# Value blocks moved behind the first norm's sums, eight staging tiles, an earlier bias load and a later residual scaling in a decoder layer on eight cores

## The diff under test

Four value blocks (2 to 5) leave the loop over `wo` and `wk`, where only 0 and 1 stay (after rounds 4 and 6); block 2 stands before the norm's ones-matmuls and blocks 3 to 7 behind them. The loads and ScalarE's copies follow the same order, so that ten tiles of values are copied between the norm's statistics and its first cast. There are eight staging tiles instead of four; the new ones use semaphores that the pooling part used before (renamed `row0` to `row3`). The bias tile gets memory of its own and is loaded with the first parameters; ScalarE waits for the state's store before the gate instead. The second norm's residual scaling runs as two chunks in each of rounds 2 to 9. The waits of VectorE and ScalarE for the conv stores go; SyncE's at the end stays.

```diff
+        self.BG = self.sb("BGLU", [128, 8], F32, o); o += 32
...
-        self.BG = self.a2_tile("BGLU", [128, 8], F32)
...
-        self.STG = [self.sb("STG%d" % i, [128, 256], F32, OFF_BT + 31232 + 1024 * i) for i in range(4)]
+        self.STG = [self.sb("STG%d" % i, [128, 256], F32, OFF_BT + (31232 if i < 4 else 13568) + 1024 * i) for i in range(8)]
...
         sp.e.dma_start(out=self.DSK, in_=self.dsk_d).then_inc(*sp.dma("dsk", 0))
+        sp.e.dma_start(out=self.BG, in_=self.bglu_d).then_inc(*sp.dma("bglu", 0))
...
     def act_glu(self, en):
         en.wait_ge("bglu", 0)
+        en.wait_ge("sssm", 0)
...
         sp.wait_ge("ztr", (7, 1))
-        sp.e.dma_start(out=self.BG, in_=self.bglu_d).then_inc(*sp.dma("bglu", 0))
...
-    RING = ([(t, j) for i in range(8) for t, j in (("wo", i), ("wk", i), ("wv", i - 2)) if j >= 0] + [("wv", 6), ("wv", 7)]
-            + [("wq", i) for i in range(8)])
-    KV = [n for i in range(8) for n in (2 * i, 2 * i + 1, 12 + 2 * i, 13 + 2 * i) if i >= 2 or n < 4] + [28, 29, 30, 31]
+    RING = ([("wo", 0), ("wk", 0), ("wo", 1), ("wk", 1), ("wo", 2), ("wk", 2), ("wo", 3), ("wk", 3), ("wo", 4), ("wk", 4), ("wv", 0),
+             ("wo", 5), ("wk", 5), ("wo", 6), ("wk", 6), ("wv", 1), ("wo", 7), ("wk", 7)]
+            + [("wv", i) for i in range(2, 8)] + [("wq", i) for i in range(8)])
+    KV = list(range(10)) + [16, 17] + list(range(10, 14)) + [18, 19, 14, 15] + list(range(20, 32))
...
+    def stg(self, k):
+        return "stg%d" % (k % 8) if k % 8 < 4 else "row%d" % (k % 4)
+
     def act_kv(self, en, n):
...
-        if k >= 4:
-            en.wait_ge("stg%d" % (k % 4), k - 4)
-        copy(en, self.STG[k % 4], self.bank_of["kv", n][:, 0:256]).then_inc(*en.sig("kvA", n))
+        if k >= 8:
+            en.wait_ge(self.stg(k), ("stg", k - 8))
+        copy(en, self.STG[k % 8], self.bank_of["kv", n][:, 0:256]).then_inc(*en.sig("kvA", n))
...
         for i in range(8):
             self.pe_ring_chunks(pe, "wo", i, self.ABT, "res")
             self.pe_keys(pe, i)
-            if i >= 2:
-                self.pe_values(pe, i - 2)
-        self.pe_values(pe, 6)
+            if i in (4, 6):
+                self.pe_values(pe, i // 2 - 2)
+        self.pe_values(pe, 2)
         self.pe_ln(pe, "1")
-        self.pe_values(pe, 7)
+        for i in range(3, 8):
+            self.pe_values(pe, i)
...
             self.act_kv(en, 2 * i)
             self.act_kv(en, 2 * i + 1)
-            if i >= 2:
-                self.act_kv(en, 12 + 2 * i)
-                self.act_kv(en, 13 + 2 * i)
-        self.act_kv(en, 28)
-        self.act_kv(en, 29)
+            if i in (4, 6):
+                self.act_kv(en, 12 + i)
+                self.act_kv(en, 13 + i)
+        self.act_kv(en, 20)
+        self.act_kv(en, 21)
         self.act_ln_stats(en, "1")
-        self.act_kv(en, 30)
-        self.act_kv(en, 31)
+        for n in range(22, 32):
+            self.act_kv(en, n)
...
     def dve_ffn(self, dve):
...
-        dve.wait_ge("scv", 0)
-        dve.wait_ge("pcv", 0)
...
             self.act_ffn_chunk(en, f)
-            if f < KC:
-                self.act_ln_scale(en, "2", f)
+            if 2 <= f < 10:
+                self.act_ln_scale(en, "2", 2 * f - 4)
+                self.act_ln_scale(en, "2", 2 * f - 3)
...
         self.act_ffn(en)
-        en.wait_ge("scv", 0)
-        en.wait_ge("pcv", 0)
         en.wait_ge("actg", FC - 1)
```

More of the change, by code:

```diff
@@ L528, in sp_u_pool @@
                 sp.wait_ge("pt", m - 2)
-                sp.wait_ge("spool%d" % (m % 2), m - 2)
+                sp.wait_ge("row%d" % (2 + m % 2), m - 2)
             else:
                 sp.wait_ge("ezero", 0)
-            sp.e.dma_start(out=es0[:, 0:15], in_=self.poolT[m]).then_inc(*sp.dma("es%d" % (m % 2), m))
+            sp.e.dma_start(out=es0[:, 0:15], in_=self.poolT[m]).then_inc(*sp.dma("row%d" % (m % 2), m))
             if m == 1:
                 self.sp_uus(sp)
-            sp.wait_ge("es%d" % (m % 2), m)
+            sp.wait_ge("row%d" % (m % 2), m)
             sp.wait_ge("upD", m)
-            sp.e.dma_start(out=self.s_pool[m], in_=es0[:, 4:19]).then_inc(*sp.dma("spool%d" % (m % 2), m))
+            sp.e.dma_start(out=self.s_pool[m], in_=es0[:, 4:19]).then_inc(*sp.dma("row%d" % (2 + m % 2), m))
             if m == 5:
@@ L575, in dve_u_pool @@
             if m >= 2:
-                dve.wait_ge("spool%d" % b0, m - 2)
+                dve.wait_ge("row%d" % (2 + b0), m - 2)
             copy(dve, e0[:, :, 0:2], pc[:, 0:32].rearrange("p (s k) -> p s k", k=2))
@@ L580, in dve_u_pool @@
             dve.wait_ge("upA", m)
-            dve.wait_ge("es%d" % b0, m)
+            dve.wait_ge("row%d" % b0, m)
             copy(dve, self.PPS[:, m, :], e0[:, 1:16, 65]).then_inc(*dve.sig("pps", m))
@@ L1064, in dve_mix @@
         dve.wait_ge("cst", 0)
-        dve.wait_ge("spool0", 6)
-        dve.wait_ge("spool1", 7)
+        dve.wait_ge("row2", 6)
+        dve.wait_ge("row3", 7)
         for it in range(11):
@@ L1082, in pool_mix @@
         pool.wait_ge("pt", 7)
-        pool.wait_ge("spool0", 6)
-        pool.wait_ge("spool1", 7)
+        pool.wait_ge("row2", 6)
+        pool.wait_ge("row3", 7)
         self.pool_spread(pool, 0)
@@ L1227, in sp_kv @@
                 dst = self.p_mem_v[n % 2, :, ((n - 16) // 2) * 256:((n - 16) // 2 + 1) * 256]
-            sp.e.dma_start(out=dst, in_=self.STG[k % 4]).then_inc(*sp.dma("stg%d" % (k % 4), k))
+            sp.e.dma_start(out=dst, in_=self.STG[k % 8]).then_inc(*sp.dma(self.stg(k), ("stg", k)))
     def sums(self, t):
@@ L1578, in act_q @@
     def act_q(self, en, mo, bs=(0, 1, 2)):
-        if mo == 10:
-            for n in range(28, 32):
-                en.wait_ge("stg%d" % (n % 4), n)
+        if mo == 8:
+            for k in range(24, 32):
+                en.wait_ge(self.stg(k), ("stg", k))
         for b in bs:
@@ L2043, in sp_program @@
         sp.wait_ge("ppool", 0)
-        sp.wait_ge("spool0", 6)
-        sp.wait_ge("spool1", 7)
+        sp.wait_ge("row2", 6)
+        sp.wait_ge("row3", 7)
         sp.wait_ge("pssm", 0)
         sp.wait_ge("sssm", 0)
-        for n in range(28, 32):
-            sp.wait_ge("stg%d" % (n % 4), n)
+        for k in range(24, 32):
+            sp.wait_ge(self.stg(k), ("stg", k))
         sp.wait_ge("pcv", 0)
```

## The computation

```python
def layer(x, mk, mv, ...):                      # D_MODEL 2048, D_FF 5632, 4 heads over 256 memory tokens
    u = x @ w_in
    a_out, new_pool = pool_mixer(u[..., :1024], pool_buf, ...)
    b_out, new_re, new_im = ssm_mixer(u[..., 1024:], ...)   # ends in z * sigmoid(z @ w_glu + b_glu)
    mix = concatenate([a_out, b_out]) @ w_out
    h = layer_norm(ALPHA * x + mix, ln1_g, ln1_b)
    h = layer_norm(ALPHA * h + cross_attn(h, mk, mv, w_q, w_o), ln2_g, ln2_b)
    f, new_conv = conv_ffn(h, conv_buf, w_gate, w_up, conv_w, conv_b, w_down)
    y = layer_norm(ALPHA * h + f, ln3_g, ln3_b)
# mk, mv = mem @ w_k, mem @ w_v: computed for the prompt and returned; for the samples they are inputs
# returned besides y: the pooling rows, the S5 state, the last conv rows (new_conv), mk and mv
```

## Baseline

| what | value |
|---|---|
| time, median of 3 runs | 2200.33 us (2194.73 to 2442.44) |
| time of the profiled execution | 2194.67 us |
| its span, slowest core (core 3) | 2192.8 us |
| spans of the other cores | 2171.5 to 2190.8 us |
| TensorE busy | 1914.1 us (87%) |
| chain that ended last | PE 68%, DVE 13%, DMA 12%, issue 4% |
| 485 to 640 us (`wo`, keys, values) | PE 155.00 of 155.00 us, granted clock 1.00, DMA share 0.95, 169 GB/s |
| 640 to 700 us (first norm, first queries) | PE 46.37 of 60.00 us, granted clock 0.80, DMA share 0.60, 106 GB/s |
| 2050 to 2193 us (end of the down projection, last norm) | PE 91.13, DVE 115.11 of 143.00 us, granted clock 0.83 |

### Its profile

How to read it: one execution, slowest core, us unless ns; L and a number is a source line. 1 busy time by engine, 2 the same in 40 slices (tenths; PEclk the granted TensorE clock), 3 DMA queues, 4 the chain that set the end, 5 groups by cost and what they waited for, 6 DMA issues and landing times.

```text
span 2192.8 us, 35472 instructions; the slowest of 8 cores (2171.5 to 2192.8 us)
## 1 busy us (share of the span) xinstructions
PE 1914.1 (87%) x12972; PEld 975.3 (44%) x12972; DVE 1085.3 (49%) x2308; ACT 671.3 (31%) x1443; POOL 224.3 (10%) x287
## 2 busy tenths in 40 slices
PE   4999536699997997669989999999999999999891
PEld 1445324345653454444434444444444444444440
DVE  7946799723338024434785333333333333343488
ACT  1211434322226344332255334113103203302234
POOL 2000555100100011110000000000000000000000
PEclk9999756699997997768999999999999999999996
DMA  9354200098993559999033334353254263335503
GB/s 161 63 84 83 47 1 1 11 241 165 160 171 64 97 90 169 166 170 161 1 58 61 67 70 79 44 107 69 37 94 79 41 114 59 61 56 110 102 20 144
DMA packets 72233, 196.11 MB, mean 89 GB/s; under 512 B 18672, under 2 KB 25840, under 8 KB 71424
## 3 DMA queue, kind: packets, MB, share of 16 engines
q0 software_dynamic: 44912, 165.70, 44.5%
q1 hardware_dynamic: 27152, 28.14, 4.4%
HBM read 343.84 MB, written 15.47 MB: 164 GB/s over the span
## 4 chain that ended last, share of the span: by engine, by line
PE 68%; DVE 13%; DMA 12%; issue 4%; ACT 1%; POOL 1%; DVEq 0%; ACTq 0%; SPq 0%; POOLq 0%
PE psb L1547 29%; PE psb L1175 14%; PE psb L1798 11%; DMA ws<-kTs 6%; PE psb L438 4%; DVE RT L114 3%; PE psb L1816 3%; DVE RW L114 2%; DMA WIN<-w_in_s 2%; DVE RW L922 2%; DMA ws<-w_o 2%; DVE TDO L124 1%; PE psb L1195 1%; PE psb L503 1%; PE psb L1111 1%
## 5 line engine op out<-in xcount | busy, mean ns | idle before, releaser
L1547 PE MATMUL psb<-AT,ws 128*128 128x512 bf16 (+1 forms) x4224 | 666.3, 319 | 11.9 <-ACT AT L128 6.0
L1547 PEld LDWEIGHTS psb<-AT,ws 128*128 128x128 bf16 x4224 | 321.6, 98 | 357.1 <-issue 24.1
L1798 PE MATMUL psb<-ACTG,ws 128*128 128x512 bf16 (+1 forms) x1536 | 240.4, 317 | 2.1 <-DVE RT L114 0.9
L133 ACT ACTIVATE GE<-psb 128x512 f32<-128x512 f32 x88 | 47.9, 593 | 465.1 <-PE psb L1547 465.1
L1798 PEld LDWEIGHTS psb<-ACTG,ws 128*128 128x128 bf16 x1536 | 115.8, 98 | 126.1 <-issue 4.2
L124 DVE SCALAR_TENSOR_TENSOR RT<-RT,psb 128x512 f32<-128x512 f32 (+1 forms) x144 | 69.5, 529 | 175.1 <-PE psb L1175 137.1
L114 DVE TENSOR_TENSOR RT<-RT,psb 128x512 f32<-128x512 f32 (+1 forms) x192 | 91.9, 527 | 128.0 <-PE psb L1798 110.3
L124 DVE SCALAR_TENSOR_TENSOR CA<-GE,CW,CA 128x975 f32<-128x975 f32 (+3 forms) x176 | 125.8, 757 | 55.2 <-ACT CA L128 50.3
L134 DVE COPY GS<-psb 128x64 f32<-128x64 f32 x44 | 9.9, 225 | 272.8 <-ACT GE L128 272.8
L1715 DVE TENSOR_REDUCE SM<-psb 4x1 f32<-4x256 f32 (+2 forms) x100 | 41.5, 416 | 202.1 <-PE psb L1674 201.7
L1175 PE MATMUL psb<-AT,ws 128*128 128x512 bf16 (+1 forms) x768 | 128.2, 323 | 11.7 <-ACT AT L128 11.3
(11 more groups left out here) (236 smaller groups left out, 2516.0 us busy)
## 6 DMA issues: line engine op xcount, KB each, us to landing
ws<-w_gate POOLq DMA_DIRECT2D x22, 1024.0 KB, 8.9
ws<-w_up POOLq DMA_DIRECT2D x22, 1024.0 KB, 8.1
ws<-kTs POOLq DMA_DIRECT2D x16, 1024.0 KB, 34.8
ws<-vs POOLq DMA_DIRECT2D x16, 1024.0 KB, 40.6
ws<-w_down POOLq DMA_DIRECT2D x32, 512.0 KB, 6.5
RT<-xr SPq DMA_DIRECT2D x4, 2180.0 KB, 34.3
ws<-w_out POOLq DMA_DIRECT2D x8, 1024.0 KB, 16.5
ws<-w_k POOLq DMA_DIRECT2D x8, 1024.0 KB, 10.6
```

Of the source, the lines that this page charges most:

```text
L133: return en.e.activation(out=out, in_=in_, func=AF.Copy)
L1547: ins = pe.e.matmul(ps[:, 0:c1 - c0], W[:, kc, mm * 128:(mm + 1) * 128], self.AT[:, kc, c0:c1], start=(kc == 0), stop=(kc == KC - 1))
L1798: ins = pe.e.matmul(banks[b][:, 0:c1 - c0], W[:, fl, (mo % 2) * 128:(mo % 2 + 1) * 128], self.ACTG[gi % 2][:, fl, c0:c1], start=(fl == 0), ...
```

## Timing with the edit

New time over old: 0.9928, so faster.

| | time | against the kernel before |
|---|---|---|
| before | 2197.07 us, median of 20 runs | |
| changed | 2182.07 us, median of 20 runs (lowest 2177.75) | ratio 0.9928, 95% interval 0.9912 to 0.9944 |

The ratio is some 15.8 us on 2197 (2197.07 x 0.0072). Some executions of both kernels showed a lower granted clock on one die and took longer; all ratios here leave them out, while medians and highest times include them.

What follows compares the result with a forecast made beforehand. Bound: TensorE in the output projection, keys and values, VectorE and ScalarE in the norm. Terms 9.5 + 6.3 + 1.5 + 1.3 = 18.6 us, from undisturbed runs of 2195 to 2200 us; predicted 2179 us, range 2169 to 2192.

Steps and rivals of the forecast that it cites:

- the dropped wait for the conv state's stores: Before the last norm: VectorE's 11.80 us wait and TensorE's 6.31 us loss go, TensorE then paces; gain 6.3 us.
- the first norm: Four value blocks moved behind the norm start it 14 us earlier; 4 to 5 us given back; net gain about 9.5 us.
- the time of the five value blocks behind the ones-matmuls: In the first norm: at least 17.5 us, estimated 20 to 21 us until the last block, DMA share already 0.95.
- The casts behind the copies: ScalarE in the first norm: ten value tiles copied, then 16 casts as a backlog at about 0.72 us each, 1.20 before.
- The staging wait of 2.96 us: Wait for a staging tile: it goes, hidden behind the values, with no gain of its own in the sum.
- The gate's bias: In the gate: loading the bias early takes out 1.51 us, counted as 1.5 us.
- The residual scaling: Before the feed-forward's second round: scaling later takes about 1.3 of the 2.68 us wait.
- The strongest way to the other side: Late value loads make TensorE wait for each, clock at half level, casts 20 us late: about 2205 us; slower by over 2% 0.02.

## Afterwards

### Why the prediction was right, and where it wasn't

Forecast were 2179 us, 18.6 us less than before; measured were 2182.07 us and a ratio of 0.9928 (0.9912 to 0.9944), some 15.8 us less. The sum came near in part by luck: one term was far too large, and two were too small.

**The main cause of the gain is the dropped wait for the conv state's stores ahead of the last norm.** With that edit alone the ratio to the kernel before was 0.9955, and the stretch from the last query to the last norm shortened by 8.7 us, out of 13.6 us that the whole change took off the mean span of the eight cores. The forecast had 6.3 us for it: the mechanism was right, the size too small. It counted the 6.31 us in which TensorE had nothing to do, and not that the matmuls behind them began at a granted clock of 0.50; over 43.2 us the clock was 0.95, where it was 1.00 once the idle was gone. Matmuls of the same kind went from 133.5 to 126.7 ns, which over 324 of them is 2.2 us.

**The step that failed is the first norm.** The forecast moved four value blocks (3.5 us of TensorE each, 14 us) behind the norm's ones-matmuls and gave back 4 to 5 us for a later first query chunk, a gain of 9.5. The 14 us were won exactly (174.2 us of projection, keys and values with the old order, 160.2 with the new). But the stretch from the ones-matmuls to the last query grew by 11.3 us, from 151.1 to 162.4, and the move was worth 2.7 us there and nothing that the total time shows: with the old order restored and all else kept, the kernel took 2181.2 us, ratio 0.9931 beside 0.9928. The term that was wrong is the time of the five value blocks behind the ones-matmuls: estimated at 20 to 21 us, measured at 26.3 (the last ended 30.7 us after the norm's start). With it the first query chunk was to end 36 us after the norm's start, 4 us later than before, and ended after 43.5 us, 11.0 us later (32.5 before). The forecast had the right limit in hand (a DMA share of 0.95, 13.3 us to landing) and drew too little from it. The matmuls moved, and their loads with them: the rounds ahead of the norm now bring fewer bytes, so the DMA share fell there (0.69 instead of 0.87 from 523 to 580 us, 0.78 instead of 0.99 over the last 33 us), while the ring of four slots had none free to load ahead. Behind the norm's start the share was 1.04, and the last three blocks ran 7.0 to 7.2 us apart, each when it landed, for 3.5 us of matmuls each. With half the bytes in blocks 3 to 7 the five ran in one piece in 17.6 us, the first query chunk ended after 34.9 us, and the stretch fell by 8.6 us to 153.8. So bytes in this stretch are the main cause of the loss; that run halves the value loads and by that also brings the query blocks earlier, and doesn't part the two. That more slots would have cured it was not tested.

**A wait that the forecast did not have** is that of the first query matmul for its weights. Their block is issued behind the value blocks and landed 34.2 us after the norm's start, 0.4 us ahead of that matmul; before, it had landed 7.3 us ahead. In the changed kernel the late casts would have held the first query chunk all the same.

**The casts behind the copies** were forecast as a backlog of 16 at about 0.72 us, and went at 0.71. What was off was only their start, at the last copied tile, which came late with the loads. With copies and casts interleaved on ScalarE, and nothing else altered, the stretch was 5.0 us shorter; so the order made the late loads cost more. What was left then was the wait for the query block.

**The staging wait of 2.96 us** vanished as said, and as said it was worth nothing by itself: with eight tiles and the old order, from the first projection matmul to the last query it is 325.3 us, with four tiles 324.7.

**The gate's bias** was forecast at 1.5 us: the gate went from 36.5 to 35.0 us. No run had it alone, but the four kernels with the early bias have 34.9 to 35.1 us, the two without it 36.5 and 37.2. In each kernel with the early bias one to three cores then wait 0.5 to 2.9 us for the second output-projection block; two cores of the kernel with the conv edit alone do so too (0.56 and 1.09 us), so this isn't the bias's doing alone.

**The residual scaling** was forecast at 1.3 us. TensorE's wait before the feed-forward's second round fell from 2.68 to 0.73 us, and the stretch is 1.8 us shorter than with the conv edit alone (1289.6 to 1287.8). No run had it alone.

**The strongest way to the other side**, value loads so late that TensorE waits for each and its clock falls, came true in kind: TensorE waited for three of the blocks, 5.05 us in all on core 3, and one block took 6.51 us instead of 3.65, at a granted clock of 0.56. Its price was put at a gain turned into a loss, 2205 us; it was the first norm's gain turned into nearly nothing. No loss was carried into the attention: from the last query to the last norm it is 1287.8 us, with the old order 1287.5.

### What to carry to other kernels

When matmuls are moved into an idle stretch, their operands' loads move too. Count the bytes that must land in the new place, at the spacing at which loads really land in a row (here 7.1 us for a 1 MB block, against 3.5 us of use), count the loads that stand behind them in the same queue (here the first query block), and ask whether the buffers let them be issued earlier; here the DMA had time to spare ahead of the burst, and all four slots were taken. Where late results must be copied by an engine that is also wanted for the critical chain, put the copies between the chain's instructions in the order in which both become ready. And before a store's completion is waited for in an engine's program, ask who needs it: one such wait, with the clock it cost, was over half of this gain.

### What the runs showed of the hardware that was not expected

- The idle of 6.3 us was followed by a granted clock of 0.50 for 3.7 us and 0.99 behind that (0.95 over 43.2 us), worth another 2.2 us; this idle stretch was dearer than its length.
- The store of the conv state, issued at 2046.13 us behind five weight loads issued from 2044.43 us on, released VectorE at 2058.30 us: some 12 us, with the DMA share at 1.07 and 265 GB/s from 2053.0 to 2059.3 us.
- Stores of value tiles (128 KB) landed in 14.3 us before, 20.7 us in the changed kernel, and 8.9 us with half the bytes in five of these. The stores themselves were the same; what else the DMA engines had to move was not.
